# Expert weights stored as contiguous 1 MB halves with one 8 KB run per partition

## The diff under test

The three arrays of expert weights are stored in another order before the launch. Each half matrix (half of the rows) becomes an array of 128 x 2048 numbers: line p holds the four rows of w1 or w3 (two of w2) that partition p gets, one behind the other. The load reads that line as one run of 8 KB. The place of every number in SBUF is the same as before, and so are the number of DMA issues (two per matrix), their bytes and their waits. Before, a partition's part of a half was four runs of 2 KB (w1, w3) or two of 4 KB (w2); the half as a whole was one contiguous 1 MB in memory then too.

```diff
                 def load(dst, src, ex, name):
                     half = dst.shape[1] // 2
-                    rows = src.shape[1] // 2
                     for s in range(2):
-                        e.dma_start(dst[:, s * half:(s + 1) * half, :],
-                                    src[bass.ds(ex, 1), s * rows:(s + 1) * rows, :].rearrange("x (k p) n -> p (x k) n", p=P)).then_inc(S[name], 16)
+                        e.dma_start(dst[:, s * half:(s + 1) * half, :].rearrange("p k n -> p (k n)"),
+                                    src[bass.ds(ex, 1), s].rearrange("x p m -> p (x m)")).then_inc(S[name], 16)
...
+    def halves(m):
+        return m.reshape(E, 2, -1, P, m.shape[2]).transpose(0, 1, 3, 2, 4).reshape(E, 2, P, -1)
...
-        "w1": f["w1"][0], "w3": f["w3"][0], "w2": f["w2"][0],
+        "w1": halves(f["w1"][0]), "w3": halves(f["w3"][0]), "w2": halves(f["w2"][0]),
```

## The program it belongs to

```python
E = 32; D_MODEL = 1024; D_EXPERT = 512; MOE_BLOCK = 128; TOP_K = 2
# each token picks a group, then two experts of it; assignments are
# sorted by expert and padded to blocks of 128 tokens
def block(args):
    tok, e = args
    xb = h[tok]
    return (jax.nn.silu(xb @ w1[e]) * (xb @ w3[e])) @ w2[e]
out = lax.map(block, (slot_tok.reshape(nb, MOE_BLOCK), block_exp))
y = jnp.zeros((T, D_MODEL)).at[slot_tok].add(out * slot_w[:, None])
```

## Where the time went without the edit

| | before |
|---|---|
| median of 3 runs | 1835.53 us (1831.9 to 1836.79) |
| the profiled execution, its own time | 1832.76 us |
| span of the profiled execution | 1831.0 us |
| TensorE matmul busy (PE) | 1642.0 us, 90% |
| weight loads: 192 issues of 1024 KB, median to landing | 7.9 us |
| DMA over the span: packets, bytes, mean rate | 177492, 334.21 MB, 183 GB/s |

### Its profile

One profiled execution on the slowest core, in us unless ns is written; L12 is line 12 of the kernel. 1 busy time (PEld: TensorE's weight loads), 2 busy tenths in 40 slices (PEclk: granted clock), 3 DMA queues, 4 the chain that ended last, 5 costly groups with the idle time before them and its releaser, 6 DMA issues. The chain is left out here.

```text
span 1831.0 us, 18101 instructions
## 1 busy us (share of the span) xinstructions
PE 1642.0 (90%) x6288; PEld 994.4 (54%) x6288; DVE 526.4 (29%) x1113; ACT 392.7 (21%) x1000; POOL 298.0 (16%) x244
## 2 busy tenths in 40 slices
PE   8999999979889999999984299999999999999950
PEld 6666666556656777777762244444444444444420
DVE  1344444322154444555522500000000000000008
ACT  1211111131024444444420011111111111111112
POOL 0000000021043334443310001111111111111106
PEclk8999999988899999999986599999999999999985
DMA  6132332151352222221101289999999999999935
GB/s 233 37 96 76 82 77 81 38 161 43 106 182 92 81 93 75 93 93 50 67 35 61 83 286 332 338 333 331 333 338 338 338 337 337 333 329 338 334 98 195
DMA packets 177492, 334.21 MB, mean 183 GB/s; under 512 B 41384, under 2 KB 71000, under 8 KB 176152
## 3 DMA queue, kind: packets, MB, share of 16 engines
q1 hardware_dynamic: 166776, 294.30, 46.3%
q0 software_dynamic: 9504, 34.61, 7.2%
q10 hardware_dynamic: 1152, 4.52, 0.6%
HBM read 281.33 MB, written 52.07 MB: 182 GB/s over the span
## 5 line engine op out<-in xcount | busy, mean ns | idle before, releaser
L2065 PE MATMUL bank<-sb_arena 128*128 128x512 f32 x1024 | 453.1, 596 | 3.6 <-ACT sb_arena L2110 2.5
L369 PE MATMUL bank<-sb_arena 128*128 128x368 f32 x1056 | 332.4, 478 | 6.8 <-DMA sb_arena<-xT 6.8
L2065 PEld LDWEIGHTS bank<-sb_arena 128*128 128x128 f32 x1024 | 193.1, 191 | 235.4 <-issue 231.0
L369 PEld LDWEIGHTS bank<-sb_arena 128*128 128x128 f32 x1056 | 202.9, 193 | 134.2 <-DMA sb_arena<-w_conv 6.8
L2081 PE MATMUL bank<-sb_arena 128*128 128x512 f32 x512 | 227.2, 597 | 7.9 <-DMA sb_arena<-w 7.9
L2164 DVE TENSOR_SCALAR sb_oidx<-sb_slot 128x1 int32 x32 | 4.9, 154 | 549.3 <-DMA d_acc<-sb_arena,sb_oidx 549.2
L2081 PEld LDWEIGHTS bank<-sb_arena 128*128 128x128 f32 x512 | 95.6, 192 | 116.5 <-issue 108.4
L2039 POOL DMA_INDIRECT d_acc<-sb_arena,sb_oidx x32 | 51.0, 1592 | 612.3 <-ACT sb_arena L2128 612.3
L933 PE MATMUL bank<-sb_arena 128*128 128x512 f32 (+1 forms) x288 | 133.9, 606 | 6.3 <-DVE sb_rlog L1537 5.0
L734 PE MATMUL bank<-sb_arena 128*128 128x384 f32 (+1 forms) x288 | 101.4, 506 | 10.5 <-DVE sb_arena L1553 8.5
L2110 ACT ACTIVATE sb_arena<-bank 128x512 f32<-128x512 f32 x66 | 35.8, 594 | 276.4 <-PE bank L2059 276.4
(11 more groups left out here) (320 smaller groups left out, 1708.3 us busy)
## 6 DMA issues: line engine op xcount, KB each, us to landing
sb_arena<-w SPq DMA_DIRECT2D x192, 1024.0 KB, 7.9
sb_arena<-w_conv SPq DMA_DIRECT2D x28, 512.0 KB, 5.0
sb_arena<-d_conv SPq DMA_DIRECT2D x7, 1792.0 KB, 7.4
d_conv<-sb_arena SPq DMA_DIRECT2D x22, 512.0 KB, 3.2
sb_arena<-d_gam SPq DMA_DIRECT2D x8, 768.0 KB, 4.0
d_x<-sb_arena SPq DMA_DIRECT2D x9, 512.0 KB, 2.6
sb_arena<-xT ACTq DMA_DIRECT2D x8, 552.0 KB, 9.4
sb_arena<-w_out SPq DMA_DIRECT2D x8, 512.0 KB, 7.5
```

What stands on the lines that cost most here:

```text
L369: last = e.matmul(bank[3 * r + s][:, 0:TN], wring[n % NV][:, k, :], xT[:, k, TN * s:TN * s + TN], start=(k == 0), stop=(k == KT - 1))
L2065: mm = e.matmul(bank[bk][:], xgT[:, k, :], w[:, k, :], start=(k == 0), stop=(k == KT - 1))
```

## A guess before measuring

TensorE was taken to bound the expert stage, with the DMA engines also full but weights arriving in time. Terms summed to -1 to +1 us, giving 1835 us, 8 times in 10 between 1828 and 1850.

## Measured

Change in run time: +0.61%.

| | before | after |
|---|---|---|
| median | 1832.41 us (1831.43 to 1836.79, 6 runs) | 1844.78 us (1841.76 to 1847.17, 6 runs) |
| ratio to before, 95% interval | | 1.0061 (1.0046 to 1.0076) |
| span of the profiled execution | 1831.0 us | 1844.2 us |

What follows compares the result with a forecast made beforehand.

Steps and rivals of the forecast that it cites:

- TensorE sets the pace and a cheaper load has nothing to shorten: Expert-stage loop: TensorE busy 100.00 of 100 us, no wait for weights shows, so cheaper weight loads gain nothing there.
- The end, 0 to 1 us saved on the last w2: Expert stage's end: TensorE waits 7.89 us for the last w2; 8 KB runs would save 0 to 1 us.
- The route to slower: Loop's gather: its packets wait behind 8 KB weight packets, landing 2.0 us later, 0.7 exposed in 30 blocks, 21 us; slower 0.23.
- the argument against that route: Stage's end: last scatter, without weight traffic, seemingly took nearly as long (1774.25 to 1784.14), so queueing hardly sets an indirect DMA's length.

## Looking back

### Why the prediction was wrong

**The main cause.** The kernel became slower because the gather of the tokens, which shares the DMA engines with the weight loads, lands later when the weights come in 8 KB packets: a median of 10.0 us after its issue where it was 8.6. TensorE reaches the tokens' transposes some 1.3 us after the old landing, and what goes beyond that shows: 10.68 us over 30 turns, nearly all of it in the 17 turns whose gather came later than that. At the stage's start it cost 3.38 us, where the first gather had taken 9.6 us (issue at 1041.70, transposes at 1051.32) and now took 13.0; 1.26 us came back in the turns after it. With the new order in memory kept and the runs cut to 2 and 4 KB again, the kernel took 1832.51 us, ratio 0.9998; with runs of 8 KB but each gather issued ahead of the older block's add into the result, 1832.53 us; with runs of 16 KB, 1965.25 us. So it is the length of the packets, and it acts through the gather alone.

**How the packets share.** GpSimd issues each gather 1.9 us behind an add, on the same queue (q0), and their packets (128 of 4 KB for each of the two, and some 30 of a few bytes together) pass the engines in that order. While the add's packets pass, the weight queue (q1) moves almost nothing: in one turn before the change 25 packets and 0.05 MB in 2.45 us, beside 122 of q0, and in one turn after it 22 packets and 0.06 MB in 2.28 us, beside 112. The two queues mix where the gather's packets pass. The DMA view of that part of the turn (packets, MB, share of the engines), before the change, after it and with runs of 16 KB:

```profile
q0 software_dynamic: 163, 0.54, 59.6%
q1 hardware_dynamic: 176, 0.36, 39.3%
```

```profile
q1 hardware_dynamic: 119, 0.97, 59.4%
q0 software_dynamic: 174, 0.59, 42.0%
```

```profile
q1 hardware_dynamic: 172, 2.56, 85.3%
q0 software_dynamic: 167, 0.55, 20.5%
```

These parts last 2.35, 3.87 and 7.11 us. Beside much the same packets of q0, the weight queue gets through a number of packets of the same size, 176, 119 and 172, and not a similar number of bytes: 0.36, 0.97 and 2.56 MB. So beside the gather the two queues share by packets, and the bytes that pass ahead of the gather's last packet are set by how long the neighbour's packets are. The Trainium skill, "DMA: Bandwidth & Descriptors", section "Queues, rings and completion order", says that each DMA engine goes round-robin between the queues that have work for it, a whole packet at a time, and that such a packet is typically 9 to 17 descriptors. The counts beside the gather agree with turns by packets; those beside the add (25 to 122) do not show such turns, and no run here shows whether a packet of this trace is what that page calls one.

**TensorE sets the pace and a cheaper load has nothing to shorten: right.** The loads did get cheaper: their share of the engines fell from 77.6% to 71.1% and a 1 MB load landed 0.3 us sooner, and no turn became shorter than 21.91 us. The Trainium skill, "Perfetto Trace Analysis", section "DMA Optimizations", advises larger pieces, such as 8 KB in place of 2 KB, for throughput where a kernel is DMA-bound. The trace agrees in so far as nearly the same bytes took 8% less of the engines' time; here TensorE was the bound, so nothing was won by it.

**The end, 0 to 1 us saved on the last w2: a miss without weight.** That wait went from 7.89 to 8.03 us.

**The route to slower: the mechanism was right, its size near, and it was argued away.** The prediction named it, each gather packet behind one long weight packet. It put a packet of 8 KB at 0.36 us, which is 0.25 more than before; by the DMA rows it is 704 us x 16 x 71.1% / 26784 = 0.30 us, 0.19 more. It had the gather 2.0 us later, and it was 1.4; it had 0.7 us exposed per turn, and it was 10.68 / 30 = 0.36. That the mean turn lost more than the 0.1 us by which 1.4 exceeds 1.3 is due to the spread of the landings: 13 turns lost nothing by their gather, and in the latest the transposes came 1.12 us late. The route gave 21 us, and the kernel lost some 12. That 1844.78 us lies inside the stated range of 1828 to 1850 does not bear the forecast out, as its sum was -1 to +1 us.

**The step that failed** is the argument against that route: the last add, with no weight traffic beside it, was issued at 1774.25 and the next stage began at 1784.14, so an indirect DMA would take nearly as long without neighbours, and its length would be mostly not from packets waiting in line. These 9.89 us are not the add's own time. The DMA view of the kernel before, 1774 to 1783 us, has that add alone, and it landed after 6.0 us, where one in the loop took a median of 8.8:

```profile
d_acc<-sb_arena,sb_oidx POOLq DMA_INDIRECT x1, 6.0
```

The other 3.9 us lie between its landing and the next stage's first load. So the trace before had an indirect DMA that was 2.8 us shorter without neighbours, and the premise was misread. The add was also the wrong witness: TensorE waits for the gather, and weight packets pass beside the gather and hardly beside the add, whose median went from 8.8 to 8.7 us with the change.

The same trace had gathers with less beside them. The second one (issued at 1054.32, no add ahead of it; while its packets passed, from 1056.7 to 1059.0 us, the weight queue moved 0.01 MB) landed after 4.5 us. The last one (issued at 1736.76 behind an add like the others, with 5 packets of the weight queue beside it from 1740.7 to 1745 us) landed after 8.2 us. The median was 8.6. So half of a gather's length was its neighbours, 3.7 us with the add ahead of it and some 0.4 us with the short weight packets. After the change the second gather took 4.3 us and the last one 8.0, and only those with weight packets beside them became longer. The span of the landings on the tile view, before and after:

```profile
DMA to landing us min/median/max: 4.5/8.6/9.6
```

```profile
DMA to landing us min/median/max: 4.3/10.1/13.0
```

So the trace before gave no reason to set the 21 us aside. It did not give their size either: 0.4 us with packets of 0.11 us, scaled to 0.36, is an estimated 1.3 us, 0.9 more and inside the 1.3 us to spare; the gathers came 1.4 us later.

### What to carry to other kernels

When a change makes packets longer on one DMA queue, ask first what other transfers share the engines, and how much time each of those has to spare before somebody waits for it; the cheaper queue can be off the critical path while its neighbour is on it. Judge a transfer's sensitivity to traffic by its own shortest and median landing, not by another transfer on the same queue, and not by when the next stage begins. Where both are wanted, long runs and a gather, issue the gather as soon as its index is there: here that made it some 10 us sooner and took back the whole loss.

### What was not expected of the hardware

Longer runs were cheaper for the DMA engines by less than the count of packets suggests: from 82832 packets to 26784, the time of the weight queue fell by only 8% (77.6% to 71.1% of the engines).

A short wait of TensorE can cost more than itself. With runs of 16 KB, 29 turns had a wait for the gather, of 2.9 us in the mean (83.8 / 29), and behind some of these waits the work ran slower; from that kernel's timeline:

```profile
1351.03 1.97 PE L2056 MATMUL bank<-sb_ident,sb_arena 128*128 128x128 f32 x8 [3.21 <-DMA sb_arena<-d_x,sb_idx]
1352.79 7.87 PE L2078 MATMUL bank<-sb_arena 128*128 128x512 f32 x16
```

Undisturbed, the same groups took 1.04 and 7.03 us. The granted clock was 0.50 from 1352 to 1354 us, the lower of the two levels (1.2 for 2.4 GHz), after TensorE had sat idle for 3.21 us. The 30 turns took 779.79 us, 122.3 more than before, and the waits shown are 83.8 us of that. Of the other 38.5 us the lower clock explains most: its mean from 1080 to 1860 us was 0.96, which is an estimated 0.04 x 780 = 31 us at full speed. This is an attribution by the trace and was not tested by itself; the rest may be waits that the brackets show only in part. With runs of 8 KB the waits were short and the clock stayed at 1.00.
